# A two-layer diffusion trunk on one core: shorter routing, and the decay of the gated attention computed inside its projection

## The diff under test

The change does three things. In the routing, pairs of VectorE operations become one, an index table lowered by 64 takes the place of an affine step, the mask of the group is formed on 4 values a token and not on 16, the two ranks are computed side by side, the first selection matrices are written by one broadcast operation each instead of one a tile, and VectorE waits for GpSimd's first gather before its next work. The decay stage is gone: its gate matmuls, with the bias as a further row of the product, run between parts of chunks 0 and 1 of the projection, and its exponentials, logarithms and subtractions beside chunks 1 to 3; the low-rank product of both directions is one matmul of 48 columns, and the five tables are loaded in the projection. The 64 modulation pieces are spread over all six chunks, also chunk 0, by a table.

```diff
@@ -1388,6 +1388,7 @@
     def gpsimd(self, pool):
         pool.wait_ge(self.rows_ready, 1)
         gather_rows(self.T, self.S, pool, 0, self.i)
+        pool.memset(self.b.nov_f, 0.0).then_inc(self.first_asked, 1)
         gather_rows(self.T, self.S, pool, 1, self.i)
 
...
@@ -1451,6 +1452,8 @@
         dve.wait_ge(T.route_landed, 64 * (i + 1))
         dve.tensor_copy(b.tri_r, b.tri)
         dve.tensor_copy(b.ones_r, f(KEEP + K_ONE, P))
+        i16_below = b.m2[:, 0, :]
+        then(ts(i16_below, i16, 64.0, None, ALU.subtract))
         dve.wait_ge(self.sig, 1)
         then(tt(sel, sc, bc(rbias, 1, S3), ALU.add))
 
@@ -1462,22 +1465,17 @@
         then(red(gmx, gs, AX.X, ALU.max))
 
         then(tt(geq, gs, bc(gmx, 2, (P, nt, NG)), ALU.is_equal))
-        then(ts(geq, geq, -64.0, 64.0, ALU.mult, ALU.add))
-        then(tt(gc, geq, bc(i16[:, 0:NG], 1, (P, nt, NG)), ALU.add))
+        then(stt(gc, geq, -64.0, bc(i16[:, 0:NG], 1, (P, nt, NG)), ALU.mult, ALU.add))
         then(red(grp, gc, AX.X, ALU.min))
-        then(tt(geq, bc(i16[:, 0:NG], 1, (P, nt, NG)), bc(grp, 2, (P, nt, NG)), ALU.is_equal))
-        then(dve.tensor_copy(ing.rearrange("p n (g e) -> p n g e", e=EPG), bc(geq, 3, (P, nt, NG, EPG))))
-
-        then(ts(m2, ing, 1.0, BIG, ALU.subtract, ALU.mult))
-        then(tt(m1, sel, ing, ALU.mult))
-        then(tt(m1, m1, m2, ALU.add))
+        then(tt(geq, bc(i16_below[:, 0:NG], 1, (P, nt, NG)), bc(grp, 2, (P, nt, NG)), ALU.is_equal))
+        then(ts(geq, geq, 1.0, BIG, ALU.subtract, ALU.mult))
+        then(tt(m1.rearrange("p n (g e) -> p n g e", e=EPG), s4, bc(geq, 3, (P, nt, NG, EPG)), ALU.add))
         for oh, e in ((oh0, e0), (oh1, e1)):
             then(red(mxv, m1, AX.X, ALU.max))
             then(tt(cand, m1, bc(mxv, 2, S3), ALU.is_equal))
-            then(ts(cand, cand, -64.0, 64.0, ALU.mult, ALU.add))
-            then(tt(cand, cand, bc(i16, 1, S3), ALU.add))
+            then(stt(cand, cand, -64.0, bc(i16, 1, S3), ALU.mult, ALU.add))
             then(red(e, cand, AX.X, ALU.min))
-            then(tt(oh, bc(i16, 1, S3), bc(e, 2, S3), ALU.is_equal))
+            then(tt(oh, bc(i16_below, 1, S3), bc(e, 2, S3), ALU.is_equal))
             if oh is oh0:
                 then(stt(m1, oh, -BIG, m1, ALU.mult, ALU.add))
         dve.tensor_tensor(b.chosen, oh0, oh1, ALU.add).then_inc(self.masks, 1)
@@ -1487,16 +1485,20 @@
         then(ins)
         dve.wait_ge(self.ranks, 1)
         dve.tensor_copy(cnt, ps[:, 1, nt * NE:(nt + 1) * NE])
-        then(dve.tensor_copy(rank, ps[:, 1, 0:nt * NE].rearrange("p (n e) -> p n e", e=NE)))
-        for oh, r in ((oh0, r0), (oh1, r1)):
-            then(tt(cand, rank, oh, ALU.mult))
-            then(red(r, cand, AX.X, ALU.add))
+        ranks = ps[:, 1, 0:nt * NE].rearrange("p (n e) -> p n e", e=NE)
+        tt(cand, ranks, oh0, ALU.mult)
+        then(tt(rank, ranks, oh1, ALU.mult))
+        red(r0, cand, AX.X, ALU.add)
+        then(red(r1, rank, AX.X, ALU.add))
         half = b.cap // 2
         for at in (slice(0, b.blk), slice(b.blk, half)):
             if at.start < at.stop:
                 for m, r in enumerate((r0, r1)):
-                    for n in range(nt):
-                        ins = ts(b.picks[0][:, m * nt + n, at], iota_cap[:, at], r[:, n:n + 1], None, ALU.is_equal)
+                    if at.start == 0:
+                        ins = tt(b.picks[0][:, m * nt:(m + 1) * nt, at], bc(iota_cap[:, at], 1, (P, nt, b.blk)), bc(r, 2, (P, nt, b.blk)), ALU.is_equal)
+                    else:
+                        for n in range(nt):
+                            ts(b.picks[0][:, m * nt + n, at], iota_cap[:, at], r[:, n:n + 1], None, ALU.is_equal)
                 if at.start == 0:
                     ins.then_inc(self.picked, 1)
         for m, r in enumerate((r0, r1)):
@@ -1506,11 +1508,14 @@
         dve.wait_ge(self.listed, 1)
         dve.tensor_copy(rows_u[0:b.blk, 0, :], ps[0:b.blk, 4, 0:NE]).then_inc(self.rows_ready, 1)
 
+        dve.wait_ge(self.first_asked, 1)
         if i == 0:
             dve.wait_ge(S.w_high, HALVES)
         for h in range(HALVES if i == 0 else 0):
             at = slice(Q * h, Q * (h + 1))
             dve.tensor_tensor(low_slot(T, 0)[:, at], raw_slot(T, 0)[:, at], high_slot(T, 0)[:, at].bitcast(F32), ALU.subtract).then_inc(S.w_low, 1)
+        ts(e0, e0, 64.0, None, ALU.add)
+        ts(e1, e1, 64.0, None, ALU.add)
         for oh, w in ((oh0, w0), (oh1, w1)):
             then(tt(cand, sc, oh, ALU.mult))
             then(red(w, cand, AX.X, ALU.add))
...
@@ -1924,23 +1937,34 @@
     hT = T.r(HI, 2, KD, NT * P)
...
+    lrT, w_g, u = f(LR, HALF), f(WG, HALF), f(GU, NT, HALF)
+    decay = [f(at, NT, HALF) for at in DECAY_AT]
+    w_lr, w_lr2 = f(MOD + 8 * D, KD, 3 * RANK), T.r(MOD + 8 * D + KD * 3 * RANK, 2, KD, 3 * RANK)
+    tm, end_x, end_c, all16, low_half = gla_tables(f)
     dests = [(q, 0, XT), (k_, 0, NT), (v, 0, NT), (v, HALF, NT), (gate, 0, XT), (gate, HALF, XT)]
-    acc, bias, row = f(GATE2, 2, HALF), f(GATE2 + 2 * HALF, 2, HALF), f(HI + 8 * D, 2, HALF)
-    assert HI + 9 * D <= BIAS
+    acc, bias, row = f(GATE2, 2, HALF), f(GATE2 + 2 * HALF, 2, HALF), f(MOD + 8 * D + 3 * KD * 3 * RANK, HALF)
     ones, silu = f(KEEP + K_ONE, P), f(KEEP + K_SILU, 2, KD)
     rows_of_w = T.slot(2).rearrange("p (h k) n -> p h k n", h=2)
 
     pieces = [(m, k) for m in range(len(GLA_SUMS)) for k in range(KD)]
-    beside = {1: 1, 2: 2, 3: 2, 4: 2, 5: 1}
-    total_at = {(1, 1): 0, (1, 5): 1, (2, 1): 2, (2, 5): 3, (3, 1): 4, (3, 5): 5, (4, 1): 6, (5, 1): 7}
+    beside = [[0] * 4 + [2] * 4, [1] * 4 + [2] * 4, [2] * 4 + [1] * 4, [2] * KD, [1] * KD, [1] * KD]
+    total_at = {(1, 1): 0, (1, 5): 1, (2, 2): 2, (2, 5): 3, (3, 1): 4, (3, 5): 5, (5, 1): 6, (5, 5): 7}
     kept_by = {2: 2, 3: 4}
+
+    gate_at = {(0, 2): (0, 0), (0, 3): (0, 1), (0, 4): (0, 2), (0, 5): (0, 3), (1, 1): (1, 0), (1, 2): (1, 1), (1, 5): (1, 2), (1, 6): (1, 3)}
+    emptied_at = {2: 0, 3: 1, 5: 2, 6: 3}
+
...
+    def gate_bank(d, n):
+        return (2, 3, 6, 7)[n] if d == 0 else n % 2
...
@@ -1960,26 +1984,51 @@
 
             @block.sync
             def _(sp):
-                sp.dma_start(w_lr, t["gla_w_in"][0][:, 6 * HALF:].rearrange("(k p) n -> p k n", p=P)).then_inc(lr_landed, 16)
-
+                for to, cols in ((slice(0, 2 * RANK), slice(6 * HALF, 6 * HALF + 2 * RANK)), (slice(2 * RANK, 3 * RANK), slice(6 * HALF + RANK, 6 * HALF + 2 * RANK))):
+                    sp.dma_start(w_lr[:, :, to], t["gla_w_in"][0][:, cols].rearrange("(k p) n -> p k n", p=P)).then_inc(lr_landed, 16)
+
+                for d in range(2):
+                    at = 32 * d
+                    sp.dma_start(w_g[at:at + RANK, :], t["gla_w_gate"][0, d]).then_inc(gate_landed, 16)
+                    sp.dma_start(w_g[at + RANK:at + RANK + 1, :], t["gla_b_gate"][0, d:d + 1, :]).then_inc(gate_landed, 16)
+                    sp.dma_start(lrT[at + RANK:at + RANK + 1, :], t["k_ones"][0:4, :].rearrange("(a r) n -> a (r n)", a=1)).then_inc(gate_landed, 16)
+                T.load_chunks(sp, ("in", 1, 2), {("in", 1, j): [(w_low, KD * (j + 1))] for j in range(6)})
+                for to, name in ((tm.rearrange("p a b n -> p (a b n)"), "k_sums"), (end_x.rearrange("p a n -> p (a n)"), "k_ends"),
+                                 (end_c.rearrange("p a n -> p (a n)"), "k_ends_ctx"), (all16, "k_all"),
+                                 (low_half.rearrange("p a n -> p (a n)"), "k_low")):
+                    sp.dma_start(to, t[name]).then_inc(tab_landed, 16)
                 T.load_chunks(sp, ("out", 1, 1), {("in", 1, j): [(w_low, KD * (j + 1))] for j in range(6)})
-                sp.wait_ge(lr_landed, 16)
+                sp.wait_ge(lr_landed, 32)
+                sp.wait_ge(tab_landed, 80)
 
             @block.tensor
             def _(pe):
                 pe.wait_ge(lr_low, 1)
                 parts = ((0, 0), (1, 0), (0, 1))
-                for d in range(2):
-                    for k in range(KD):
-                        for m, (a, b) in enumerate(parts):
-                            ins = pe.matmul(ps[0:RANK, 4 + d, :], w_lr2[:, a, k, d * RANK:(d + 1) * RANK], hT[:, b, k, :],
-                                            start=(k == 0 and m == 0), stop=(k == KD - 1 and m == 2))
+                for k in range(KD):
+                    for m, (a, b) in enumerate(parts):
+                        ins = pe.matmul(ps[0:3 * RANK, 4, :], w_lr2[:, a, k, :], hT[:, b, k, :],
+                                        start=(k == 0 and m == 0), stop=(k == KD - 1 and m == 2))
                 ins.then_inc(lr_done, 1)
+
+                def gate(d, n):
+                    if (d, n) == (0, 0):
+                        pe.wait_ge(gate_landed, 96)
+                        pe.wait_ge(proj_evac, 1)
+                    if (d, n) == (1, 0):
+                        pe.wait_ge(proj_evac, 2)
+                    if d == 1 and n >= 2:
+                        pe.wait_ge(z_ready, 4 + n - 1)
```

(141 more changed lines are left out.)

6 lines of the change are left out of this document (3 added, 3 removed).

## What the kernel has to compute

```python
def gla_layer(hx, hc, w_in, w_gate, b_gate, norm_g, w_out, need_ctx):
    def project(h):
        q, k, v, gate, lf, lb = jnp.split(h @ w_in, cuts, axis=-1)     # 512, 512, 1024, 1024, 16, 16

        def log_decay(lr, d):
            z = (lr @ w_gate[d] + b_gate[d]).astype(jnp.float32)
            return heads(jax.nn.log_sigmoid(z) / C_TAU, C_HEADS, C_DK)
...
def moe(h, router_w, router_bias, w1, w3, w2):
    scores = jax.nn.sigmoid((h @ router_w).astype(jnp.float32))
    sel = scores + router_bias.astype(jnp.float32)
    grp_score = lax.top_k(sel.reshape(t, N_GROUPS, per_group), 2)[0].sum(-1)
    grp = jnp.argmax(grp_score, axis=-1)
    in_grp = (jnp.arange(N_EXPERTS) // per_group)[None, :] == grp[:, None]
    _, idx = lax.top_k(jnp.where(in_grp, sel, -jnp.inf), TOP_K)
    w_sel = jnp.take_along_axis(scores, idx, axis=-1)
    w_sel = w_sel / jnp.sum(w_sel, axis=-1, keepdims=True)
...
```

## Baseline

| | us |
|---|---|
| median of 3 runs | 1451.63 (1446.42 to 1452.29) |
| the profiled execution, its own time | 1449.48 |
| its span in the profile | 1447.5 |
| TensorE busy | 1140.1 (79%) |
| VectorE busy | 676.3 (47%) |
| ScalarE busy | 487.2 (34%) |
| granted TensorE clock, mean | 0.877 |

### One profiled run, no edit

The page is one execution under the profiler, slowest core; times in us unless marked ns, Lnnn a source line. Parts: engine busy times, 40 slices in busy tenths (PEclk is TensorE's granted clock), DMA queues, the critical chain, the costliest instruction groups (busy, mean ns, idle before and its releaser), DMA issues. The chain is left out here.

```text
span 1447.5 us, 13667 instructions
## 1 busy us (share of the span) xinstructions
PE 1140.1 (79%) x5181; PEld 735.6 (51%) x5181; DVE 676.3 (47%) x1046; ACT 487.2 (34%) x699; POOL 97.4 (7%) x84
## 2 busy tenths in 40 slices
PE   4999988996964899999992299975955399877880
PEld 2776754565434688888881157743522233333330
DVE  1533125444145799888882657734542322010113
ACT  3422224343021677777771333424221010000001
POOL 0000002110001010000002011100000000000001
PEclk9999987897975899999996589977978599999995
DMA  9654337230028689999943657722034889999983
GB/s 373 248 210 175 116 140 280 97 118 3 0 92 370 264 351 401 412 415 412 410 179 109 226 203 264 275 92 77 1 120 154 326 299 388 402 392 404 401 369 110
DMA packets 67034, 350.27 MB, mean 242 GB/s; under 512 B 10260, under 2 KB 14484, under 8 KB 50196
## 3 DMA queue, kind: packets, MB, share of 16 engines
q1 hardware_dynamic: 50262, 300.37, 53.1%
q0 software_dynamic: 10000, 35.93, 7.0%
q10 hardware_dynamic: 6706, 13.07, 2.4%
HBM read 328.58 MB, written 20.77 MB: 241 GB/s over the span
## 5 line engine op out<-in xcount | busy, mean ns | idle before, releaser
L1571 PE MATMUL ps<-upper_split,low_split 128*128 128x512 f32 x768 | 189.3, 400 | 9.3 <-DVE low_split L1707 6.9
L1571 PEld LDWEIGHTS ps<-upper_split,low_split 128*128 128x128 f32 x768 | 146.4, 193 | 41.4 <-DVE low_split L1707 8.2
L488 PE MATMUL ps<-upper_split 128*128 128x512 f32 x576 | 138.6, 399 | 6.3 <-DVE upper_split L594 3.3
L488 PEld LDWEIGHTS ps<-upper_split 128*128 128x128 f32 x576 | 108.6, 191 | 37.8 <-issue 10.8
L1697 DVE TENSOR_TENSOR upper_split<-upper,upper_split 128x2048 fp32r<-128x2048 f32 x48 | 107.6, 2286 | 8.8 <-ACT upper_split L1640 8.8
L1150 PE MATMUL ps<-ring,low 128*64 128x512 f32 x288 | 96.9, 647 | 15.0 <-DMA ring<-moe_w 13.3
L1697 DVE TENSOR_TENSOR ring_split<-ring,upper_split 128x2048 fp32r<-128x2048 f32 x46 | 103.2, 2286 | 8.8 <-ACT upper_split L1640 8.7
L1150 PE MATMUL ps<-upper,low 128*64 128x512 f32 x256 | 87.8, 638 | 21.2 <-DMA ring<-moe_w 13.2
L1989 PE MATMUL ps<-upper_split 128*128 128x512 f32 x432 | 103.0, 397 | 0.0
L1640 ACT ACTIVATE upper_split<-upper 128x2048 fp32r<-128x2048 f32 x48 | 89.3, 1908 | 30.8 <-PE ps L1571 25.2
L1358 POOL DMA_INDIRECT low<-h_rows,keep x33 | 45.8, 1388 | 778.4 <-DVE keep L1507 369.5
(11 more groups left out here) (280 smaller groups left out, 1677.7 us busy)
## 6 DMA issues: line engine op xcount, KB each, us to landing
upper<-moe_w SPq DMA_DIRECT2D x52, 2048.0 KB, 18.6
ring<-moe_w SPq DMA_DIRECT2D x42, 2048.0 KB, 11.1
ring<-w_mod SPq DMA_DIRECT2D x14, 2048.0 KB, 7.6
ring<-w_mod POOLq DMA_DIRECT2D x16, 1024.0 KB, 6.0
ring<-gla_w_in SPq DMA_DIRECT2D x6, 2048.0 KB, 10.6
ring<-att_w_in SPq DMA_DIRECT2D x5, 2048.0 KB, 7.9
low<-moe_w SPq DMA_DIRECT2D x5, 2048.0 KB, 41.2
expert_rows<-low ACTq DMA_DIRECT2D x16, 512.0 KB, 10.4
```

What stands on the lines that cost most here:

```text
L488: ins = pe.matmul(ps[:, g, :], left, right, start=(k == 0 and m == 0), stop=(k == KD - 1 and m == 2))
L1571: ins = pe.matmul(ps[:, bank, :], tokens[:, part, k * P:(k + 1) * P], high[:, piece * HALF:(piece + 1) * HALF], start=(part == 0 and first ...
```

## On the chip

Change in run time: -1.7%.

| | before | after |
|---|---|---|
| median, us | 1450.97 (1446.42 to 1452.29, 4 runs) | 1425.46 (1424.01 to 1429.05, 4 runs) |
| ratio, 95% interval | | 0.9833 [0.9805, 0.9862] |
| span of the profiled execution | 1447.5 | 1423.5 |
| granted TensorE clock, mean | 0.877 | 0.884 |

A forecast was written before the change was run, and what follows sets the result against it. TensorE was taken to bound the projection; -32 - 5.5 - 4 + 7 + 6 - 2 = -30.5 us on 1451.63 gave 1421, stated as 1420 us. No range was given; the strongest contrary case was about 1460 us.

The forecast's parts named there:

- the 33 us between the projection and the attention: Between layer 1's projection, the second layer's, and its gated attention: decay stage and table wait vanish, 32 us removed.
- What it costs in the projection: Second layer's projection, bounded by TensorE: 7 us of gate matmuls plus 6 us of stalls are added.
- eight gate matmuls: Moved into the projection: 14.01 us together at about half clock before, so about 7 us there.
- 6 us for waits: In the projection: 6 us of stalls from nearly full VectorE and the second direction's gates waiting for ScalarE.
- the second direction's wait for ScalarE's evacuation: In the projection: its gate matmuls wait for chunk 0's evacuation behind exponentials, logarithms and table loads; within 6 us of stalls.
- VectorE would be nearly full: In the projection: VectorE, busy 14.68 of 20 us, takes on 24 operations of 0.7 us, some 17 us.
- The routing: In each layer's routing: some five dependent VectorE operations and three fences fewer, about 2 us a layer, 4 us in both.
- The two operations whose distance the forecast read as 0.5 us: In the routing's VectorE chain: two links taken as 0.5 us from start to start, supporting about 2 us a layer.
- The low-rank product: Ahead of the projection: 48 matmuls of 13.75 us become 24, counted as 5.5 us saved because the first run at low clock.
- starting at full clock: Attention after the projection: should start at full clock instead of 0.59, taking 2 us back.

## Looking back

### Why the prediction was right, and where two of its terms were off

**The main cause is the 33 us between the projection and the attention.** In the kernel before, ScalarE's last evacuation of the projection ended at 958.46 us and TensorE's first transposes of the gated attention began at 991.48 us; in the kernel after the two lie at 969.43 and 969.74 us. From the last projection matmul to those transposes it was 34.5 us and is 1.8 us: 32.7 us gone, where 32 had been forecast. Of it, waits for memory, with the low clock behind them, were about a third: with the decay stage kept and only its weights, biases and tables loaded in the projection, the kernel took 1439.4 us against 1449.76 us (ratio 0.9934 [0.9911, 0.9958]), 10.4 us less. The rest was the stage's own chain: matmuls at half clock, two VectorE operations and an exponential a tile, then logarithms and subtractions.

**What it costs in the projection was forecast at 13 us and is 15.8 us** (107.6 to 123.4 us from its first to its last matmul). The sum had 7 us for eight gate matmuls and 6 us for waits. With the gate matmuls alone put into it, and the decay's work on VectorE and ScalarE left out, the projection took 115.1 us: 7.5 us more than before, and in that a former wait of 1.9 us for the last modulation sums is gone. So 1.05 us a gate, 8.4 us where 7 had been forecast, and 1 us besides whose cause is open account for it. The remaining 8.3 us, 123.4 less 115.1, are time in which VectorE or ScalarE holds TensorE: it waits 6.1 us for gate operations and an evacuation, and 12 matmuls between two of these waits took 4.57 us that take 2.8 us elsewhere, at a granted clock of 0.57. Those 1.8 us are not a price of the clock, since the next matmul waited for VectorE's last gate operation either way. The forecast looked for the stall in the second direction's wait for ScalarE's evacuation; that one was 0.6 us, so its 6 us, where 8.3 were measured, stood mostly at the wrong place. The long ones, 2.4, 1.7 and 1.5 us, were for VectorE's gate operations, in line behind modulation pieces; that VectorE would be nearly full the forecast had said.

**Part of the change worked against the rest.** With the modulation pieces put back to their old places, and everything else of the change kept, the projection took 119.0 us and no wait for a gate operation was left; the run took 1422.54 us (ratio 0.9818 [0.9776, 0.986], against 0.9833 [0.9805, 0.9862] with the new places). The traces differ by 4.4 us in that stage, and two other runs with the new places took 123.4 us there too; the times differ by an amount that they do not resolve. The prediction did not price the spread at all. Pieces beside the first chunk make VectorE come early to the third sum, which waits for the total of the first; there it stood idle for 6.6 us, from 865 us to 871.6 us, and could not run ahead with weight splits and gates, which then came late. This chain of causes is read from the trace; the run shows only that the places are worth the 4.4 us.

**The routing was forecast at -4 us and gave nothing that can be measured.** The chain itself shrank as forecast, 2 us a layer: to the indices it fell by 2.0 us in layer 0 (16.6 to 14.6 us) and 1.8 us in layer 1. The two operations whose distance the forecast read as 0.5 us have a third between them (they begin at 442.55, 442.75 and 442.96 us), so one operation is worth 0.2 to 0.26 us: the five that are gone up to the choice of both experts gave 1.2 us (6.5 to 5.3 us), and the ranks and the first selection matrices the rest. The error was to take the chain for what ends last. The new routing put alone into the kernel before took 1449.54 us, ratio 0.9995 [0.9974, 1.0015]. In layer 0 the rows that the first gather fetches landed no sooner, though it had been issued 5.6 us earlier: the DMA engines, with the expert weights in them, were busy at a share of 0.94 or more in every window of 2 us up to 465 us, and of 0.84 up to 467 us. With the last of those loads asked for only after the rows had landed, they landed 3 us sooner, and from the logits to the last expert matmul of layer 0 it took 330.7 us in place of 333.8; asked for just behind the gather instead, it changed nothing, since it still ran beside it. The Trainium skill says in DMA: Bandwidth & Descriptors, under Queues, rings and completion order, that a DMA engine takes turns between its queues packet by packet, and that a semaphore's increment lands only after every earlier write of that engine, across queues. By the second statement weights under way hold back the news of a small gather, and the trace agrees in that the rows were told of when the backlog ended, but no run here parts the data from the news. In layer 1, from the attention's last product to the first expert matmul, 99.8 us became 99.0 us: the chain's 1.8 us were mostly lost again, for the routing began 1.2 us later after the norm's transposes, and the rows came 0.65 us later after their indices. Why the block began later was not tested. Nor is it shown that the 0.8 us are more than scatter: the same stretch took 99.4 to 99.8 us in five other kernels with the new routing, and 98.5 us in one with the old routing, where the rows came 4.4 us after their indices and not 7.2.

**The smaller terms.** The low-rank product fell by 6.2 us but began 1.3 us later, as its weights now come in two loads: 4.9 us net, where 5.5 were forecast. The attention gained 1.6 us from starting at full clock, where 2 were forecast. That gain is not secure: in two other runs with the same attention, those with the sixth matrix asked for later, its transposes started at the low clock behind a wait of 2.2 us and its stretch took 64.0 and 64.1 us, as before the change.

The sum of the forecast was -30.5 us; the runs gave -25.5 us and the two traces -24.0 us. Of the 6.5 us between forecast and traces, 3 are the routing (1.0 us in the traces, where 4 were forecast) and 2.8 the projection; the other terms were each off by less than 1 us.

### What to carry to other kernels

A stage that stands alone between two matmul stages was here worth its whole length, 32.7 us, once it was dissolved. What it costs inside the stage that takes it is its matmuls plus the waits of the most loaded in-order engine: count that engine's queue step by step, and move other work there only after looking at what it will then wait for. Loading the next stage's small tables a stage earlier was here a third of such a gain for a few lines. Before shortening a chain, look at what ends last behind it: here it ended in a gather, and the gather in a full DMA queue.

### What the runs showed of the hardware that was not expected

In the projection of the kernel after, a wait of 1.5 us of TensorE was followed by a granted clock of 0.57 in a window of 4 us, while 27 us earlier another of 2.4 us had not been; with the modulation pieces at their old places and no such waits it stayed at 1.00. The fall came at the same place in two other runs with the same projection (0.57 and 0.58). It cost nothing: in the three traces the 12 matmuls at the lower clock took 4.57, 4.50 and 4.40 us and the wait behind them 1.66, 1.73 and 1.82 us, which is 6.2 us together each time, as VectorE set when TensorE could go on. So a lower clock between two waits is not to be added to the waits.

The issue of the first gather on GpSimd took 5.29 us in the kernel before, where two VectorE subtractions of 128x2048 ran beside it, and 1.17 us in the kernel after, where VectorE was made to wait for it. There the second gather's issue ran beside the two subtractions instead, and took 2.96 us in place of 0.94. In another run with the old routing the first one took 5.28 us. The Trainium skill (GPSIMD Engine Reference, Specifications) says that GpSimd shares its SBUF interface with VectorE, and that VectorE's instructions with two SBUF inputs contend for it; those subtractions are of that kind, and the trace agrees. It gained nothing here, since the landing waited for other transfers.
